# Attention blocks of 128 queries: the scores of block i+1 issued ahead of the denominators and P·V of block i

### What is the reference?

```python
def _sink_attention(q, k, v, q_pos, k_pos, sinks):
    bt, nb, qb = q.shape[:3]
    qg = q.reshape(bt, nb, qb, N_KV_HEADS, GROUP, HEAD_DIM)
    s = jnp.einsum('bnqkgd,bnskd->bnkgqs', qg, k,
                   preferred_element_type=jnp.float32) * (HEAD_DIM ** -0.5)
    rel = q_pos[:, :, None] - k_pos[:, None, :]
    mask = (rel >= 0) & (rel < WINDOW) & (k_pos[:, None, :] >= 0)
    s = jnp.where(mask[None, :, None, None], s, NEG)
    sink = sinks.astype(jnp.float32).reshape(1, 1, N_KV_HEADS, GROUP, 1, 1)
    m = jnp.maximum(jnp.max(s, axis=-1, keepdims=True), sink)
    p = jnp.exp(s - m)
    denom = jnp.sum(p, axis=-1, keepdims=True) + jnp.exp(sink - m)
    p = (p / denom).astype(v.dtype)
    o = jnp.einsum('bnkgqs,bnskd->bnqkgd', p, v)
    return o.reshape(bt, nb * qb, N_HEADS * HEAD_DIM)
```

### Which lines change?

The block's work is cut into `stage1` (scores, exponential, mask) and `stage2` (denominators, reciprocal, P·V, product). The loop issues `stage1(blk)` and then `stage2(blk - 1)`, with a last `stage2` behind the loop, so that `stage2` of the last block of a tile stands by itself. The rotation `TB` has four buffers in place of three. Besides, the matmuls of the two head halves `e` are issued alternately where they stood one half after the other, and the scores of both halves become one group, so that the exponential of half 0 waits for the scores of half 1 too. The sample tile has one block, which changes in the order of its matmuls alone. Nothing else in the arithmetic changes. The diff:

```diff
@@ -226,7 +226,7 @@
         ACTP = Rot([mkbuf("act%d" % i, [128, 4, 512], BF16) for i in range(2)])
         T32 = Rot([mkbuf("t32_%d" % i, [128, 520], F32) for i in range(4)])
         RS = Rot([mkbuf("rs%d" % i, [128, 512], F32) for i in range(2)])
-        TB = Rot([mkbuf("tb%d" % i, [128, 512], BF16) for i in range(3)])
+        TB = Rot([mkbuf("tb%d" % i, [128, 512], BF16) for i in range(4)])
         P2 = Rot([mkbuf("p2_%d" % i, [128, 2, 512], BF16) for i in range(4)])
         KTC = mkbuf("KTC", [128, 16, 128], BF16)
         CARRY = mkbuf("CARRY", [128, 2, 2], F32)
@@ -737,27 +737,30 @@
                                 return
                             qt = st["qt"]
                             ot = P2.get()
-                            for blk in range(n // 128):
+                            bst = {}
+
+                            def stage1(blk):
                                 q0 = blk * 128
                                 kown = c0 - 2 + q0
-                                vown = kown // 128
                                 be = [bank(), bank()]
                                 pe_ = [TB.get(), TB.get()]
-                                for e in range(2):
-                                    es_ = slice(e * 64, (e + 1) * 64)
-                                    bke, rke = be[e]
-                                    if kind != "sample":
-                                        tr.mm([(bke[:, 0:256].rearrange("p (c q) -> p c q", c=2), KT[es_, kown - 128:kown], qt.t[es_, :, q0:q0 + 128], True, True),
-                                               (bke[:, 256:512].rearrange("p (c q) -> p c q", c=2), KT[es_, kown:kown + 128], qt.t[es_, :, q0:q0 + 128], True, True)],
-                                              [slot.res, qt.res], [rke])
-                                    else:
-                                        mlist = []
-                                        for b in range(16):
-                                            for c_ in range(2):
-                                                o = bke[:, c_ * 128 + b * 8:c_ * 128 + b * 8 + 8]
+                                mlist = []
+                                if kind != "sample":
+                                    for (c_lo, k_lo) in ((0, kown - 128), (256, kown)):
+                                        for e in range(2):
+                                            es_ = slice(e * 64, (e + 1) * 64)
+                                            mlist.append((be[e][0][:, c_lo:c_lo + 256].rearrange("p (c q) -> p c q", c=2), KT[es_, k_lo:k_lo + 128], qt.t[es_, :, q0:q0 + 128], True, True))
+                                else:
+                                    for b in range(16):
+                                        for c_ in range(2):
+                                            for e in range(2):
+                                                es_ = slice(e * 64, (e + 1) * 64)
+                                                o = be[e][0][:, c_ * 128 + b * 8:c_ * 128 + b * 8 + 8]
                                                 mlist.append((o, KTC.t[es_, b, :], qt.t[es_, c_, b * 8:(b + 1) * 8], True, True))
-                                        mlist.append((bke[:, 256:512].rearrange("p (c q) -> p c q", c=2), KT[es_, kown:kown + 128], qt.t[es_, :, q0:q0 + 128], True, True))
-                                        tr.mm(mlist, [slot.res, KTC.res, qt.res], [rke])
+                                    for e in range(2):
+                                        es_ = slice(e * 64, (e + 1) * 64)
+                                        mlist.append((be[e][0][:, 256:512].rearrange("p (c q) -> p c q", c=2), KT[es_, kown:kown + 128], qt.t[es_, :, q0:q0 + 128], True, True))
+                                tr.mm(mlist, [slot.res, KTC.res, qt.res], [be[0][1], be[1][1]])
                                 if kind != "sample":
                                     mi = 2 if (ti == 1 and blk == 0) else 0
                                 else:
@@ -768,8 +771,15 @@
                                     ACT(pe_[e].t[:, :], bke[:, :], AF.Exp, [rke], [pe_[e].res], scale=0.125)
                                     p4 = pe_[e].t[:, :].rearrange("p (t c q) -> p t c q", t=2, c=2)
                                     PTT(p4, p4, msk, ALU.mult, [pe_[e].res, MASKS.res], [pe_[e].res])
+                                bst[blk] = pe_
+
+                            def stage2(blk):
+                                q0 = blk * 128
+                                kown = c0 - 2 + q0
+                                vown = kown // 128
+                                pe_ = bst.pop(blk)
                                 bd_, rd_ = bank()
-                                tr.mm([(bd_[e * 64:(e + 1) * 64, 0:256], ONES.t[:, 0:64], pe_[e].t[:, t_ * 256:(t_ + 1) * 256], t_ == 0, t_ == 1) for e in range(2) for t_ in range(2)],
+                                tr.mm([(bd_[e * 64:(e + 1) * 64, 0:256], ONES.t[:, 0:64], pe_[e].t[:, t_ * 256:(t_ + 1) * 256], t_ == 0, t_ == 1) for t_ in range(2) for e in range(2)],
                                       [pe_[0].res, pe_[1].res, ONES.res], [rd_])
                                 rden = RS.get()
                                 r3 = rden.t[:, 0:256].rearrange("p (h q) -> p h q", h=2)
@@ -777,21 +787,32 @@
                                 tr.op("dve", lambda e, rden=rden: e.reciprocal(out=rden.t[:, 0:256], in_=rden.t[:, 0:256]), [rden.res], [rden.res])
                                 bo, ro = bank()
                                 mlist = []
-                                for e in range(2):
-                                    es_ = slice(e * 64, (e + 1) * 64)
-                                    if kind != "sample":
-                                        mlist.append((bo[es_, 0:256], Vg[:, vown - 1, :], pe_[e].t[:, 0:256], True, False))
-                                        mlist.append((bo[es_, 0:256], Vg[:, vown, :], pe_[e].t[:, 256:512], False, True))
-                                    else:
+                                if kind != "sample":
+                                    for (vb_, lo, st_, sp_) in ((vown - 1, 0, True, False), (vown, 256, False, True)):
+                                        for e in range(2):
+                                            es_ = slice(e * 64, (e + 1) * 64)
+                                            mlist.append((bo[es_, 0:256], Vg[:, vb_, :], pe_[e].t[:, lo:lo + 256], st_, sp_))
+                                else:
+                                    for e in range(2):
+                                        es_ = slice(e * 64, (e + 1) * 64)
                                         mlist.append((bo[es_, 0:256], Vg[:, vown, :], pe_[e].t[:, 256:512], True, False))
-                                        for b in range(16):
-                                            for c_ in range(2):
+                                    for b in range(16):
+                                        for c_ in range(2):
+                                            for e in range(2):
+                                                es_ = slice(e * 64, (e + 1) * 64)
                                                 o = bo[es_, c_ * 128 + b * 8:c_ * 128 + b * 8 + 8]
                                                 r_ = pe_[e].t[:, c_ * 128 + b * 8:c_ * 128 + b * 8 + 8]
                                                 mlist.append((o, vc[:, b, :], r_, False, (b == 15 and c_ == 1)))
                                 tr.mm(mlist, [slot.res, pe_[0].res, pe_[1].res], [ro])
                                 TT(ot.t[:, :, q0:q0 + 128], bo[:, 0:256].rearrange("p (c q) -> p c q", c=2),
                                    rden.t[:, 0:256].rearrange("p (c q) -> p c q", c=2), ALU.mult, [ro, rden.res], [ot.res])
+
+                            nblk = n // 128
+                            for blk in range(nblk):
+                                stage1(blk)
+                                if blk >= 1:
+                                    stage2(blk - 1)
+                            stage2(nblk - 1)
                             for i in range(8):
                                 bd, rd = bank()
                                 tr.mm([(bd[:, :n], Wo_[:, c, i * 128:(i + 1) * 128], ot.t[:, c, :n], c == 0, c == 1) for c in range(2)], [slot.res, ot.res], [rd])
```

### What did one profiled run look like?

How to read it: one execution, slowest core, us unless ns; L and a number is a source line. 1 busy time by engine, 2 the same in 40 slices (tenths; PEclk the granted TensorE clock), 3 DMA queues, 4 the chain that set the end, 5 groups by cost and what they waited for, 6 DMA issues and landing times.

```text
span 3884.2 us, 52856 instructions; the slowest of 8 cores (3860.7 to 3884.2 us)
## 1 busy us (share of the span) xinstructions
PE 2988.2 (77%) x17791; PEld 1493.7 (38%) x18040; DVE 1873.8 (48%) x3515; ACT 770.3 (20%) x1469; POOL 325.6 (8%) x329
## 2 busy tenths in 40 slices
PE   3599999267776999994717999975545554999996
PEld 3255554123332555542413444432222222444443
DVE  1444445266665444454404444465555555544456
ACT  1611111230006111115105111141111114211113
POOL 0000000000000000001000000003333331000000
PEclk9799999679987999996957999987666666999996
DMA  8622212901122222118194111133302021012202
GB/s 179 96 33 33 33 17 33 140 2 22 23 33 35 33 33 33 17 23 90 57 165 65 33 33 33 17 43 49 48 13 44 17 40 33 1 33 35 48 1 93
DMA packets 154493, 175.88 MB, mean 45 GB/s; under 512 B 38565, under 2 KB 116005, under 8 KB 154170
## 3 DMA queue, kind: packets, MB, share of 16 engines
q0 software_dynamic: 134544, 134.33, 23.8%
q1 hardware_dynamic: 19690, 38.18, 3.2%
HBM read 290.14 MB, written 17.05 MB: 79 GB/s over the span
## 4 chain that ended last, share of the span: by engine, by line
PE 69%; ACT 8%; issue 7%; DVE 7%; DMA 6%; POOL 3%; DVEq 0%; ACTq 0%; SPq 0%; POOLq 0%
PE bk L89 67%; DMA ring<-w_ada 4%; ACT tb L273 3%; POOL tb L279 3%; ACT Hb L273 3%; DVE t L276 2%; DVE t L288 2%; DMA act<-xin 2%; PE bk L297 2%; ACT rs L273 1%; DVE rs L777 1%; DVE p L276 1%; DVE X L288 1%; DMA ring<-wadakv 0%; DVE t L283 0%
## 5 line engine op out<-in xcount | busy, mean ns | idle before, releaser
L89 PE MATMUL bk<-Hb,ring 128*128 128x512 bf16 (+2 forms) x9727 | 1762.1, 338 | 42.4 <-DVE t L276 16.9
L89 PEld LDWEIGHTS bk<-Hb,ring 128*128 128x128 bf16 x9920 | 867.0, 99 | 913.6 <-issue 80.3
L276 DVE TENSOR_TENSOR act<-t,bk 128x512 bf16<-128x512 f32 (+2 forms) x484 | 280.3, 579 | 944.0 <-PE bk L89 882.0
L89 PE MATMUL bk<-act,ring 128*128 128x512 bf16 (+2 forms) x3848 | 690.9, 335 | 7.2 <-DVE t L276 3.4
L273 ACT ACTIVATE t<-bk 128x512 f32<-128x512 f32 (+2 forms) x532 | 269.2, 508 | 2041.5 <-PE bk L89 1885.8
L288 DVE SCALAR_TENSOR_TENSOR X<-bk,Gb,X 128x512 f32<-128x512 f32 (+1 forms) x864 | 591.9, 705 | 77.9 <-PE bk L89 9.9
L89 PE MATMUL bk<-tb,ONES 128*64 128x256 bf16 (+3 forms) x616 | 184.2, 437 | 439.2 <-POOL tb L279 247.2
L89 PEld LDWEIGHTS bk<-act,ring 128*128 128x128 bf16 x3872 | 336.6, 98 | 344.7 <-issue 10.6
L89 PE MATMUL bk<-p,ring 128*128 128x512 bf16 (+3 forms) x944 | 214.0, 404 | 129.6 <-DVE p L276 111.6
L89 PEld LDWEIGHTS bk<-tb,ONES 128*128 128x128 bf16 (+1 forms) x624 | 50.6, 118 | 569.9 <-issue 563.6
L288 DVE SCALAR_TENSOR_TENSOR t<-X,Ab,rs 128x512 f32<-128x512 f32 (+1 forms) x256 | 159.7, 697 | 175.0 <-ACT rs L273 175.0
(11 more groups left out here) (87 smaller groups left out, 1100.7 us busy)
## 6 DMA issues: line engine op xcount, KB each, us to landing
ring<-w_ada POOLq DMA_DIRECT2D x12, 3072.0 KB, 34.0
ring<-wg POOLq DMA_DIRECT2D x20, 1024.0 KB, 11.9
ring<-wu POOLq DMA_DIRECT2D x20, 1024.0 KB, 18.1
ring<-wd POOLq DMA_DIRECT2D x20, 1024.0 KB, 22.2
act<-xin SPq DMA_DIRECT2D x18, 512.0 KB, 4.6
y_p<-act SPq DMA_DIRECT2D x16, 512.0 KB, 2.6
ring<-cwin POOLq DMA_DIRECT2D x12, 512.0 KB, 13.0
act<-ropec SPq DMA_DIRECT2D x20, 256.0 KB, 2.9
```

The lines of the kernel that those rows point to most:

```text
L89: ins = e.matmul(o, l, r, start=st, stop=sp)
L276: tr.op("dve", lambda e: e.tensor_tensor(out=out, in0=in0, in1=in1, op=op), reads, writes)
```

### How long did it take before?

| what | value |
|---|---|
| timed runs | 3885.25 and 4331.37 us |
| profiled execution's own time | 3886.47 us |
| its span in the trace, slowest core | 3884.2 us (all cores 3860.7 to 3884.2) |
| busy, share of the span | PE 77%, PEld 38%, DVE 48%, ACT 20%, POOL 8% |
| mean granted TensorE clock of the slowest core | 0.864 of full speed |
| masks on GpSimd, first and last start | 2640.9 and 3261.4 us |

### What was predicted before the run?

The prediction took a 5.00 us round trip to bound each block before and VectorE, at 2.85 us, after. Savings of 103 us from the lookahead and 5 us from alternating halves took 3885 us to about 3777 us, range 3730 to 3830 us.

### Faster or slower?

Faster: a run takes 3.1% less time than it did.

The kernel after the change takes 0.969 of the time before, with a 95% interval of 0.9676 to 0.9705. The profiled execution took 3766.33 us against 3886.47 us.

What follows compares the result with a forecast made beforehand.

Steps and rivals of the forecast that it cites:

- A round trip of 5.00 us through TensorE, ScalarE and GpSimd bounded a block before: Attention blocks before the change: no engine is full; next matmuls start 5.00 us after the last, with TensorE waiting for masks.
- With two blocks in flight VectorE becomes the limit: Attention blocks after: VectorE's sink, reciprocal and product need 2.81 us, against 2.5 us of round trip and 2.3 us of GpSimd.
- 2.85 us a block, 103 us in all: Prompt tiles: 5.00 - 2.85 = 2.15 us saved, for three of four blocks in each of 16 tiles, is 103 us.
- Alternating the head halves brings 5 us: A tile's first and last matmuls: alternating halves may take off some tenths of a us, 5 us in all.
- The fourth buffer hardly matters to the norms: Norms: the fourth buffer was expected to hardly matter; no separate size was given.
- The clock, as the way to miss: Attention stage: TensorE's clock held at 0.5 adds some 105 us, leaving 3880 us; a rising clock could give 3735 us.

### Why was the prediction right?

The prediction gave 3777 us (3730 to 3830) from 3885 us; the profiled execution took 3766.33 us, and the ratio is 0.969 (0.9676 to 0.9705). The main cause is the lookahead: with the scores of the next block issued ahead of this block's denominators and P·V, and nothing else but the fourth buffer, the kernel took 0.9697 of the time before; with the fourth buffer and the alternating halves but the old issue order it took 0.9951.

- *A round trip of 5.00 us through TensorE, ScalarE and GpSimd bounded a block before, and VectorE had slack under it.* Right. A second reciprocal of 1.75 us in every block of the kernel before cost 30 us (22 to 39), about what the last block of each of the 20 tiles pays (20 x 1.86 = 37 us), not the 127 us that 68 blocks would have paid; blocks stayed 5.01 us apart.
- *With two blocks in flight VectorE becomes the limit.* Right. The chain in a prompt tile after the change goes from one VectorE instruction to the next, and the same second reciprocal now cost 125 us, nearly all of the 127 us: a block went from 2.72 to 4.57 us, by 1.85 of the 1.86 us added, which leaves VectorE no slack. Masks (two of 1.15 us) and the round trip over two blocks (2.5 us each) lie below that.
- *2.85 us a block, 103 us in all.* A little too slow: 2.72 us were measured, because the next sink addition starts before the product's recorded end, so that the 2.81 us of VectorE for each block overlap a little. From the first to the last reciprocal a prompt tile took 15.01 us before and 8.17 us after, 6.84 x 16 = 109 us. This is the term that was mis-sized, by 6 us.
- *Alternating the head halves brings 5 us, on a tile's first and last matmuls.* The size was about right and the place was wrong, so that the size came out by luck. Added to the lookahead, the alternation takes the stage (first to last reciprocal) from 510.3 to 505.9 us, 4 us. The matmuls of a prompt block take as long in either order (0.64 us for the denominators); the gain is in the sample tile, where 66 matmuls went from 3.81 to 2.11 us: behind each of the first three sample tiles the next tile's first reciprocal came 1.8 to 2.3 us sooner. With the old issue order the alternation and the fourth buffer alone made the kernel 0.9951 (0.9922 to 0.998) of the time before.
- *The fourth buffer hardly matters to the norms.* Not far off. Behind the attention the kernels with four buffers need 613.4 to 614.3 us on the cores read, and those with three 615.7 to 617.2 us: 1 to 4 us. Both the lookahead without the alternation (613.4 to 613.6 us) and the alternation without the lookahead (613.9 to 614.1 us) show it, and of the change they share only the buffer; by itself the buffer was not tried.
- *The clock, as the way to miss.* It did not come. Between a prompt tile's first and last reciprocal TensorE was granted 0.50, its lower level, before and after; after the change it is off the path there. The 32 matmuls of a tile's q projection ran at 1.00 and took 7.07 us before and after, so the denser small matmuls did not pull them down to the lower level. The rise of the stage's mean from 0.66 to 0.71 is mostly the shorter time at 0.50, and it shortened no q projection.

Of the 119.7 us between the profiled spans, 114.8 us lie in the attention and 2.7 us behind it. The remaining 2.2 us lie ahead of it, where the cores of one run differ by 21 to 26 us, and were not traced to a part of the change.

### What carries over to other kernels?

Where one engine waits for a chain of others and each has slack, issue the next block's first half ahead of this block's second half. As the new period, expect the longer of the busiest engine's own work for a block and the round trip divided by the blocks in flight; both could be read here from one block of the timeline before (2.81 us of VectorE against 5.00 / 2), and 2.72 us were measured. Whether an engine bounds the rhythm is tested by giving it a second, useless copy of its longest instruction: here the same reciprocal cost 30 us before the change and 125 us after it. The next step in this kernel could be on the reciprocal, which is now on the path in every block. But the prompt tiles' 16 x 8.17 = 131 us are only a quarter of the stage's 505.9 us; the rest lies between one tile's last reciprocal and the next tile's first (about 20 us each time between prompt tiles, before and after), and the lookahead did not touch it. By the two chains a shorter mask would have paid in every block before the change, and pays once in a tile after it; neither was tried.

### What did the runs show of the hardware that was not expected?

Small matmuls that use different halves of the array run closer together if the halves alternate: 66 matmuls of the sample tile took 3.81 us with one half after the other and 2.11 us alternating, both at a granted clock of 0.50, while four matmuls of 256 columns took 0.64 us in both orders.

GpSimd's masks and VectorE's reciprocals now overlap for 3.3 of the 7.0 us of reciprocals in the prompt tile shown (1.6 us in one before), and neither is slowed: all 136 masks take 1142 to 1156 ns (1144 to 1153 before) and all 68 reciprocals 1752 to 1755 ns (1752 to 1754 before).

The rotation over six PSUM banks already shows: the scores of a prompt tile's last block wait 0.42 us for the product that frees their bank, and 2.05 us where each block has a second reciprocal. The Trainium skill says under "Trainium Kernel Development and Optimization", Best Practices, that consistent bubbles can mean that SBUF or PSUM ran out; the trace agrees that the wait is there, but at 0.42 us it is off the path, which stays on VectorE.
